# A two-layer decoder step: tables stored by GpSimd, block loads issued sooner, and the diagonal added behind the scan

## The chip, the cores and the metric

The kernel runs on one core of one Trainium2 chip. The metric is the device time of one execution in microseconds (us); lower is better. Times of the kernel before come from three executions and from one more view, the profile, which is one execution recorded instruction by instruction.

## The reference, cut to what matters

One inference step of a two-layer decoder for 512 prompt tokens and 8 x 8 sample tokens, with a width of 1024, in float32.

```python
for layer in range(2):
    x = x + mixer[layer](rmsnorm(x))          # layer 0: attention, layer 1: S5 state space
    x = x + hier_moe(rmsnorm(x))              # top 2 of 32 experts, FF = 128
y = rmsnorm(x)

# mixer 1, per group g of 16 channels with 64 complex states:
h[l] = abar * h[l-1] + bbar @ u[l]            # lax.associative_scan over positions
y[l] = Re(c @ h[l]) + d * u[l]
out  = (gelu(y) @ w_a) * sigmoid(gelu(y) @ w_b)
```

The expert layer gathers the tokens of each expert, runs `silu(x @ w_gate) * (x @ w_up) @ w_down`, and adds each token's two weighted results to x.

## The kernel before

Each engine has its own program, written out by hand, and semaphores set the order between them. There is no planner. A phase ends when four engines (TensorE, VectorE, ScalarE, GpSimd) have called `end_phase` (L312): each drains, adds one to `phase_done` and waits for all four. SP is not part of it. SP's program (L366 to L542) is one queue of DMA issues with waits between them; what stands behind a wait on SP is issued only when that wait is over. ScalarE and GpSimd also issue DMAs.

**Phase 3: output projection of attention, router logits, and preparation of the state-space layer.** TensorE multiplies with w_o tile by tile (L1725). VectorE adds to X, normalizes, and between the tiles builds the eight blocks of W (`w_block`, L1303), which SP stores to `block_scratch` (L445). GpSimd meanwhile builds two kinds of tables in two halves (L600 to L621): the rotation table ER and the decay table RHO, 16 pairs of groups at a time. It announces each half by `rot_ready`. SP stores them in `tables(half)` (L422), eight DMAs a half, inside the loop that stores W; GpSimd waits for the first half's landing (L603) before it overwrites the buffers. All of this stands on SP inside `experts(0)`, ahead of the weights of the fourth expert (L440 to L450).

**Phase 4: layer 0's experts** (`moe`, one in each engine's program). The 32 experts are worked off in 16 pairs. Weights go through 11 slots of SBUF, 1.5 MB each, in the order ORDER0; `experts(layer)` (L432) issues gate and up weights of each expert and, one pair behind, the down weights. A slot is free for the next expert when TensorE has released the pair before in it. GpSimd gathers the tokens of a pair from `xn_scratch` by an indirect DMA (L632) and scatters the results to `y_scratch` (L641). VectorE waits in layer 0 for `rot_out` (L1395) before it writes R1, which lies over the table buffers. When the last scatter has landed (`all_stored`), SP issues `rows_back` (L488): the results go back token tile by token tile, five tiles, into four buffers; the fifth waits until the first buffer has been used. In layer 0 SP issues, ahead of the fifth tile, the loads of blocks 0 to 3 of `block_scratch` into slots 3, 4, 5 and 7 (L493), 1472 KB each. VectorE adds each tile to X, ScalarE and VectorE normalize it, and SP copies the normalized rows into AL, a layout of 72 partitions (64 of the prompt, 8 of the samples) with eight positions each (L509): the four prompt tiles first, 512 KB each, and then the sample tile, 256 KB. GpSimd's first copy of phase 5 waits for all five (L692).

**Phase 5: the state-space layer.** The 32 pairs of groups are worked off in eight blocks of four. TensorE (L1950) goes through NB + 3 rounds: in round k it transposes W and the inputs of block k (`scan_inputs`), computes the outputs of block k - 2 (`outputs`), the taps of block k (`taps`) and the chunk sums of block k (`chunk_sums`), and transposes the results of block k - 3. ScalarE copies the taps into KP (L1008, `kp_ready`) and issues the loads of blocks 4 to 7 (L1014). VectorE (L1486), for each block, builds the diagonal matrix DTMP of d (L1494), waits for `kp_ready`, adds DTMP to the taps in KP (L1498, `taps_ready`), waits for the chunk sums (`g_done`), and runs the scan: rotate, two scans, rotate back, into HB (L1500 to L1517, `h_ready`). SP (L514) waits for `taps_ready` and issues eight SBUF to SBUF copies of 64 KB, which lay the taps out as a Toeplitz matrix in TT (L519). `outputs(k)` waits for the landing of these copies and for `h_ready` (L1921).

Of the kernel before, what the change touches and what calls it, by code (L numbers as in the profile page):

```python
# [21 lines left out]
NT = 5  # L22
# [48 lines left out]
def build(nc, x_prompt, x_sample, cache_k, cache_v, st_re, st_im, norm_mix, norm_ffn, norm_final,  # L71
# [4 lines left out]
    with ctx:  # L76
# [290 lines left out]
        def _(sp):  # L367
# [53 lines left out]

            def tables(half):  # L422
                sp.wait_ge(S("rot_ready"), half + 1)
                for kk in range(NB // 2):
                    k = half * NB // 2 + kk
                    bs = slice(BP * kk, BP * kk + BP)
                    sp.dma_start(blk_d[k][:, ROT_AT:RHO_AT].rearrange("p (r g j) -> p r g j", r=2, g=BP), ER[:, :, bs, :]
                                 ).then_inc(S("rot_out"), 16)
                    sp.dma_start(blk_d[k][:, RHO_AT:W_AT].rearrange("p (g j) -> p g j", g=BP), RHO[:, bs, :]
                                 ).then_inc(S("rot_out"), 16)  # L430

            def experts(layer):  # L432
                for i in range(PAIRS + 1):
                    for e in (2 * i, 2 * i + 1) if i < PAIRS else ():
                        q = Q_M[layer] + e
                        if layer == 0 and e < RS + XS and SLOT[q] == RS:
                            sp.wait_ge(phase, NENG * 2)
                            sp.wait_ge(S("bb_out"), 32)
                            sp.dma_start(INW, in_d).then_inc(S("ins_in"), 16)
                        if layer == 0 and e < RS + XS and SLOT[q] == RS + 2:  # L440
                            for k in range(NB):
                                if k == 4:
                                    tables(0)
                                sp.wait_ge(S("w_ready"), k + 1)
                                sp.dma_start(blk_d[k][:, W_AT:BLK_F], WSB[:, k % 2].rearrange("p r g n -> p (r g n)")  # L445
                                             ).then_inc(S(f"vec_out{k % 2}"), 16)
                            tables(1)
                            for b in range(2):
                                sp.wait_ge(S(f"vec_out{b}"), 16 * NB)
                            sp.wait_ge(S("rot_out"), 32 * NB)  # L450
                        if e == RS + XS:
                            sp.wait_ge(S("logits"), layer + 1)
                        if e == RS + XS + 1:
                            sp.wait_ge(S(f"xn_stored{layer}"), 16 * NT)
                        if freed(q):
                            room(q, 0)
                        r = slot(SLOT[q])
                        for w, src in enumerate((w_gate, w_up)):
                            sp.dma_start(r[:, w * D:(w + 1) * D].rearrange("p (c f) -> p c f", c=KC),  # L459
                                         src[layer, e].rearrange("(p c) f -> p c f", p=P)).then_inc(S(f"ring_full{SLOT[q]}"), 16)  # L460
# [27 lines left out]
            def rows_back(layer):  # L488

                sp.wait_ge(S("all_stored"), layer + 1)  # L490
                for t in range(NT):
                    if layer == 0 and t == 4:
                        for k in range(4):  # L493
                            ring_load(Q_SSM + k, [(slot(SLOT[Q_SSM + k])[:, 0:BLK_F], blk_d[k])])
                    if t >= 4:
# [4 lines left out]

            experts(0)
            sp.wait_ge(S("ring_free"), Q_SSM)
            sp.dma_start(INS, in_d).then_inc(S("ins_in"), 16)
# [4 lines left out]
            rows_back(0)  # L508
            for t in range(NT):  # L509
                sp.wait_ge(S("xn_done"), 2 * NT + t + 1)  # L510
                rows = AL[t:PCH:4, :, :] if t < 4 else AL[PCH:NCH, :, :]
                sp.dma_start(rows, XN[0:ROWS[t], t, :]).then_inc(S("al_in"), 16)
# [33 lines left out]
        def _(pool):  # L546
# [53 lines left out]
            for half in range(2):  # L600
# [8 lines left out]
                for lv in range(1, 6):  # L609
# [10 lines left out]
                    ch(pool.tensor_tensor(o[1], t1, t2, ALU.add))  # L620
                pool.sem_inc(S("rot_ready"), 1)  # L621
            end_phase(pool, 3)
# [430 lines left out]
        def _(dve):  # L1053
# [278 lines left out]
            def moe(layer, ph):  # L1332
# [60 lines left out]
                ch(ve.tensor_copy(SDIV, SDI))  # L1393
                if layer == 0:
                    dve.wait_ge(S("rot_out"), 32 * NB)  # L1395
                ve.tensor_tensor(R1, bc(IOTA[:, 0:P].unsqueeze(1).unsqueeze(1), [P, NT, 2, P]),
# [89 lines left out]
            for k in range(NB):  # L1486
# [6 lines left out]
                dve.wait_ge(S(f"ring_full{SLOT[Q_SSM + k]}"), full(Q_SSM + k))  # L1493
                ch(ve.tensor_tensor(DTMP, bc(EYE.unsqueeze(1).unsqueeze(1), [CH, 2, BP, CH]),  # L1494
                                    bc(DCOL[:, :, gs].unsqueeze(3), [CH, 2, BP, CH]), ALU.mult))
                dve.wait_ge(S("kp_ready"), k + 1)
                v = KP[k % 2][:, :, :, 112:128]
                ve.tensor_tensor(v, v, DTMP, ALU.add).then_inc(S("taps_ready"), 1)  # L1498
                dve.wait_ge(S("g_done"), k + 1)
# [17 lines left out]
                ch(ve.tensor_copy(HF[:, :, gs], h[:, :, :, NCH]))  # L1517
                dve.sem_inc(S("h_ready"), 1)

            for n in range(2):  # L1520
# [517 lines left out]
```

## Time and profile before

| | us |
|---|---|
| three executions | 997.69, 1004.15, 1005.42 |
| median | 1004.15 |
| the profiled execution | 1005.42 |
| its span, first to last instruction | 1003.7 |

The span is split by the page into busy time of each engine: TensorE's matmuls 759.7 us, its weight loads 459.0 (they overlap the matmuls), VectorE 426.0, ScalarE 261.2, GpSimd 153.4. The phases that matter here lie at these times: phase 3 from 266 to 363 us, layer 0's experts with their return to X from 363 to 569, the state-space blocks from 569 to 671, and the gated linear unit behind them.

How to read the rows: a timeline row has its start, its duration, engine, line of the kernel, operation, what is written and read, the number of instructions merged in the row, and in brackets the idle time ahead of it and who ended it. An engine name with a q, as SPq, is its sequencer, where DMAs are issued. A row of the chain of waits has start, duration and what the chain went through; a DMA row there runs from the issue to the landing.

### The profile page before, as it was taken

The page shows a single profiled execution, that of the slowest core. Times are in us where ns is not written, and L with a number is a line of the kernel's source. Part 1 is how long each engine was busy: PE and PEld are TensorE (multiplying, and loading weights), DVE is VectorE, ACT ScalarE, POOL GpSimd, SP SyncE. Part 2 cuts the span into 40 slices and gives each one's busy share as a digit, 9 for nine tenths or more (in the row PEclk, how much of TensorE's full clock was granted, in tenths as well). Part 3 has the DMA queues.
Part 4 walks back from the last instruction along what each step waited for, and adds up shares of the span by engine and source line. Part 5 has one row for each costly group of instructions (what it writes and reads, how often), then busy time and mean ns, then how long its engine had stood idle before and what let it go on. Part 6 is the DMA issues. An engine that isn't in the chain of part 4 may idle for free.

```text
span 1003.7 us, 12208 instructions
## 1 busy us (share of the span) xinstructions
PE 759.7 (76%) x4643; PEld 459.0 (46%) x4643; DVE 426.0 (42%) x922; ACT 261.2 (26%) x554; POOL 153.4 (15%) x218
## 2 busy tenths in 40 slices
PE   4999948889899654999750088979999945999750
PEld 3344426776545343555430066744434533555420
DVE  3478675884259852121115466621011243121117
ACT  5020015553110110232213054530013420232113
POOL 1010000000396801232110021000000001222110
PEclk9999976897599955999995589979999965999885
DMA  9461116000324297999958746694040193999946
GB/s 347 117 200 61 47 71 235 1 2 1 100 87 147 102 365 283 355 409 411 405 190 359 170 98 176 125 298 175 1 167 22 42 344 118 373 410 409 406 171 241
DMA packets 74803, 201.77 MB, mean 201 GB/s; under 512 B 14808, under 2 KB 29528, under 8 KB 73688
## 3 DMA queue, kind: packets, MB, share of 16 engines
q1 hardware_dynamic: 57784, 161.77, 44.8%
q0 software_dynamic: 9696, 19.75, 5.7%
q10 hardware_dynamic: 7264, 19.46, 5.3%
q8 instruction: 38, 0.62, 0.3%
q14 instruction: 21, 0.17, 0.1%
HBM read 171.64 MB, written 39.39 MB: 210 GB/s over the span
## 4 chain that ended last, share of the span: by engine, by line
PE 50%; DMA 16%; DVE 15%; SPq 7%; ACT 6%; issue 4%; POOL 0%; PEldq 0%; DVEq 0%; POOLq 0%; ACTq 0%; PEld 0%
PE PSUM L1985 13%; PE PSUM L1582 9%; PE PSUM L1793 8%; SPq L459 4%; DMA PH<-y_scratch 4%; DMA XNT<-in_moe_w_up 3%; PE PSUM L1813 3%; DMA RING<-in_attn_w_qkv 2%; DMA PH<-in_moe_w_up 2%; PE PSUM L1781 2%; PE PSUM L1931 2%; DVE XNT L734 2%; PE PSUM L1935 2%; SPq L519 2%; DVE X L1465 2%
## 5 line engine op out<-in xcount | busy, mean ns | idle before, releaser
L1582 PE MATMUL PSUM<-RING,XNT 128*128 128x512 f32 (+2 forms) x256 | 96.2, 574 | 3.3 <-DMA RING<-in_attn_w_qkv 2.2
L1985 PE MATMUL PSUM<-PH,XNT 128*128 128x512 f32 (+1 forms) x220 | 88.1, 593 | 0.3 <-PE PSUM L1985 0.3
L632 POOL DMA_INDIRECT PH<-xn_scratch,PH x32 | 32.5, 1016 | 359.0 <-DVEq L1410 247.5
L1793 PE MATMUL PSUM<-RING,PH 128*64 128x256 f32 x384 | 77.0, 425 | 12.9 <-DMA PH<-in_moe_w_up 6.5
L1793 PE MATMUL PSUM<-PH 128*64 128x256 f32 x384 | 66.9, 407 | 9.4 <-DMA RING<-in_moe_w_up 5.8
L1441 DVE TENSOR_TENSOR PH<-PH,PSUM 128x128 f32<-128x128 f32 x32 | 9.2, 289 | 149.6 <-ACT PH L936 149.6
L1582 PEld LDWEIGHTS PSUM<-RING,XNT 128*128 128x128 f32 (+1 forms) x256 | 40.9, 179 | 54.0 <-issue 49.0
L1740 PE MATMUL PSUM<-RING,PH 128*128 128x512 f32 (+1 forms) x160 | 62.6, 593 | 0.0
L1793 PEld LDWEIGHTS PSUM<-RING,PH 128*64 128x64 f32 x384 | 45.4, 154 | 35.9 <-issue 21.1
L708 ACT ACTIVATE XNT<-X 128x1024 f32<-128x1024 f32 (+1 forms) x25 | 26.4, 1054 | 123.0 <-DVE X L1323 64.7
L1985 PEld LDWEIGHTS PSUM<-PH,XNT 128*128 128x128 f32 (+1 forms) x220 | 36.4, 180 | 47.9 <-issue 47.8
L1526 DVE TENSOR_TENSOR PH<-PSUM,PH 128x512 f32<-128x512 f32 (+1 forms) x10 | 6.9, 689 | 116.5 <-ACT PH L1040 116.5
L1793 PEld LDWEIGHTS PSUM<-PH 128*64 128x64 f32 x384 | 39.9, 147 | 28.2 <-issue 13.8
L931 ACT ACTIVATE PH<-PSUM 128x1024 f32<-128x1024 f32 x32 | 32.8, 1025 | 73.2 <-PE PSUM L1781 73.2
L1781 PE MATMUL PSUM<-IDENT,PH 128*128 128x128 f32 x256 | 38.7, 297 | 14.9 <-DMA PH<-xn_scratch,PH 14.9
L641 POOL DMA_INDIRECT y_scratch<-PH x32 | 32.0, 999 | 92.5 <-DVE PH L1436 86.7
L1781 PEld LDWEIGHTS PSUM<-IDENT,PH 128*128 128x128 f32 x256 | 32.3, 196 | 26.6 <-issue 26.6
L1985 PE MATMUL PSUM<-RING,XNT 128*128 128x512 f32 (+1 forms) x100 | 43.4, 613 | 1.3 <-ACT XNT L1018 1.3
L1436 DVE COPY PH<-PSUM 128x512 f32<-128x512 f32 x32 | 22.1, 692 | 49.6 <-PE PSUM L1813 25.8
L936 ACT ACTIVATE PH<-PSUM 128x128 f32<-128x128 f32 x32 | 8.9, 278 | 127.2 <-PE PSUM L1793 127.2
L1740 PEld LDWEIGHTS PSUM<-RING,PH 128*128 128x128 f32 (+1 forms) x160 | 26.3, 179 | 33.2 <-issue 33.2
L1793 PE MATMUL PSUM<-XNT,PH 128*64 128x256 f32 x256 | 36.3, 380 | 3.3 <-DMA XNT<-in_moe_w_up 3.3
(369 smaller groups left out, 1377.9 us busy)
## 6 DMA issues: line engine op xcount, KB each, us to landing
RING<-in_moe_w_gate SPq DMA_DIRECT2D x24, 512.0 KB
RING<-in_moe_w_up SPq DMA_DIRECT2D x24, 512.0 KB
PH<-in_moe_w_gate SPq DMA_DIRECT2D x24, 512.0 KB
PH<-in_moe_w_up SPq DMA_DIRECT2D x24, 512.0 KB
RING<-in_moe_w_down SPq DMA_DIRECT2D x24, 512.0 KB
PH<-in_moe_w_down SPq DMA_DIRECT2D x24, 512.0 KB
XNT<-in_moe_w_gate SPq DMA_DIRECT2D x16, 512.0 KB
XNT<-in_moe_w_up SPq DMA_DIRECT2D x16, 512.0 KB
```

The costliest lines, as they stand in the source:

```text
L459: sp.dma_start(r[:, w * D:(w + 1) * D].rearrange("p (c f) -> p c f", c=KC), src[layer, e].rearrange("(p c) f -> p c f", p=P)).then_inc(S(f ...
L632: pool.indirect_dma_start(out=XG[:, i % 2, :], out_offset=None, in_=xn_d[layer], in_offset=bass.IndirectOffsetOnAxis(ap=IDX[:, i:i + 1], a ...
L641: pool.indirect_dma_start(out=y_d[layer], out_offset=bass.IndirectOffsetOnAxis(ap=IDXS[:, i:i + 1], axis=0), in_=YB[:, i % 2, :], in_offse ...
L708: nc.scalar.activation(XN[0:r, t, :], X[0:r, t, :], ACT.Square, accum_out=SS[0:r, n, t:t + 1]).then_inc(S("squares"), 1)
L931: nc.scalar.activation(XGT[:, i % 2, :, :], bank(0, 2).rearrange("p b (c t) -> p (b c) t", c=4), ACT.Copy).then_inc(S("xgt_ready"), 1)
L1436: ve.tensor_copy(YB[:, b, 0:512], PSUM[:, 4 + 2 * b, :]).then_inc(S("yb_dve"), 1)
L1582: last = te.matmul(PSUM[lo:hi, b0 + col // 512, col % 512:col % 512 + n], XT[:, c, t * P:t * P + r], RING[:, c // 2, (c % 2) * QKV + col:( ...
L1740: last = te.matmul(PSUM[p0:p0 + r, 4 + 2 * (t % 2) + n, :], OT[:, c, t * P:t * P + r], slot(SLOT[q])[:, (c % 3) * D + n * 512:(c % 3) * D ...
L1781: last = te.transpose(PSUM[:, c // 4, (c % 4) * P:(c % 4 + 1) * P], xg[:, c, :], IDENT[:, :])
L1793: last = te.matmul(PSUM[m * 64:(m + 1) * 64, 2 + i % 2, 0:2 * FF], XGT[:, i % 2, c, m * 64:(m + 1) * 64], gu[:, :, c, :], start=(c == 0), ...
L1813: last = te.matmul(PSUM[m * 64:(m + 1) * 64, 4 + 2 * b + n, :], HID[:, b, m, :], r[:, 2 * D + n * 512:2 * D + (n + 1) * 512], start=True, ...
L1985: last = te.matmul(PSUM[p0:p0 + r, 2 * (i % 2) + w, :], XT[:, c, t * P:t * P + r], slot(SLOT[q])[:, (2 * (c % 3) + w) * 512:(2 * (c % 3) + ...
```

## The change

Four edits. The tables are stored by GpSimd's own DMAs, at the end of each half, and GpSimd waits for all of them before it ends phase 3; SP's `tables`, its waits, and VectorE's wait in phase 4 are gone. SP issues the loads of blocks 0 to 3 right behind layer 0's last expert weights, ahead of the input load, the state loads and `rows_back`. The copies into AL start with the sample tile, t = 4, whose wait is for all five tiles, and go on with tiles 0 to 3. VectorE builds DTMP and adds it to the taps behind the scan of the same block.

```diff
@@ SP @@
-            def tables(half):
-                sp.wait_ge(S("rot_ready"), half + 1)
-                ...
             def experts(layer):
 ...
                             for k in range(NB):
-                                if k == 4:
-                                    tables(0)
                                 sp.wait_ge(S("w_ready"), k + 1)
                                 sp.dma_start(blk_d[k][:, W_AT:BLK_F], WSB[:, k % 2].rearrange("p r g n -> p (r g n)")
                                              ).then_inc(S(f"vec_out{k % 2}"), 16)
-                            tables(1)
                             for b in range(2):
                                 sp.wait_ge(S(f"vec_out{b}"), 16 * NB)
-                            sp.wait_ge(S("rot_out"), 32 * NB)
 ...
                 sp.wait_ge(S("all_stored"), layer + 1)
                 for t in range(NT):
-                    if layer == 0 and t == 4:
-                        for k in range(4):
-                            ring_load(Q_SSM + k, [(slot(SLOT[Q_SSM + k])[:, 0:BLK_F], blk_d[k])])
 ...
             experts(0)
+            sp.wait_ge(S("rot_out"), 16 * 2 * NB)
+            for k in range(4):
+                ring_load(Q_SSM + k, [(slot(SLOT[Q_SSM + k])[:, 0:BLK_F], blk_d[k])])
             sp.wait_ge(S("ring_free"), Q_SSM)
             sp.dma_start(INS, in_d).then_inc(S("ins_in"), 16)
 ...
             rows_back(0)
-            for t in range(NT):
+            for t in [4, 0, 1, 2, 3]:
                 sp.wait_ge(S("xn_done"), 2 * NT + t + 1)
                 rows = AL[t:PCH:4, :, :] if t < 4 else AL[PCH:NCH, :, :]
                 sp.dma_start(rows, XN[0:ROWS[t], t, :]).then_inc(S("al_in"), 16)
@@ GpSimd @@
-                pool.sem_inc(S("rot_ready"), 1)
+                for kk in range(NB // 2):
+                    k = half * NB // 2 + kk
+                    bs = slice(BP * kk, BP * kk + BP)
+                    pool.dma_start(blk_d[k][:, ROT_AT:RHO_AT].rearrange("p (r g j) -> p r g j", r=2, g=BP), ER[:, :, bs, :]
+                                   ).then_inc(S("rot_out"), 16)
+                    pool.dma_start(blk_d[k][:, RHO_AT:W_AT].rearrange("p (g j) -> p g j", g=BP), RHO[:, bs, :]
+                                   ).then_inc(S("rot_out"), 16)
+            pool.wait_ge(S("rot_out"), 32 * NB)
             end_phase(pool, 3)
@@ VectorE, experts @@
-                if layer == 0:
-                    dve.wait_ge(S("rot_out"), 32 * NB)
@@ VectorE, state-space blocks @@
                 dve.wait_ge(S(f"ring_full{SLOT[Q_SSM + k]}"), full(Q_SSM + k))
-                ch(ve.tensor_tensor(DTMP, bc(EYE.unsqueeze(1).unsqueeze(1), [CH, 2, BP, CH]),
-                                    bc(DCOL[:, :, gs].unsqueeze(3), [CH, 2, BP, CH]), ALU.mult))
-                dve.wait_ge(S("kp_ready"), k + 1)
-                v = KP[k % 2][:, :, :, 112:128]
-                ve.tensor_tensor(v, v, DTMP, ALU.add).then_inc(S("taps_ready"), 1)
                 dve.wait_ge(S("g_done"), k + 1)
 ...
                 dve.sem_inc(S("h_ready"), 1)
+                ch(ve.tensor_tensor(DTMP, bc(EYE.unsqueeze(1).unsqueeze(1), [CH, 2, BP, CH]),
+                                    bc(DCOL[:, :, gs].unsqueeze(3), [CH, 2, BP, CH]), ALU.mult))
+                dve.wait_ge(S("kp_ready"), k + 1)
+                v = KP[k % 2][:, :, :, 112:128]
+                ve.tensor_tensor(v, v, DTMP, ALU.add).then_inc(S("taps_ready"), 1)
```

## Rows read from the trace of the kernel before

**Rows 1.** The page, part 4: shares of the chain that ended last, by engine.

```profile
PE 50%; DMA 16%; DVE 15%; SPq 7%; ACT 6%; issue 4%; POOL 0%; PEldq 0%; DVEq 0%; POOLq 0%; ACTq 0%; PEld 0%
```

**Rows 2.** Timeline of phase 3's end: SP, GpSimd and TensorE.

```profile
319.75 0.13 POOL L604 MEMSET PH<- 128x16 f32 x1 [9.23 <-DMA block_scratch<-PH]
...
344.93 0.32 SPq L445 DMA_DIRECT2D block_scratch<-PH  x1
...
347.81 1.27 POOL L620 TENSOR_TENSOR PH<-PH 128x512 f32<-128x512 f32 x1
...
357.10 0.33 SPq L459 DMA_DIRECT2D PH<-in_moe_w_gate  x1
...
361.54 1.92 PE L756 MATMUL PSUM<-PH,XNT 128*64 128x36 f32 x16 [0.69 <-ACT XNT L725]
```

**Rows 3.** The chain of waits at the first gather of each layer's experts.

```profile
386.07 7.01 DMA PH<-xn_scratch,PH
...
839.61 4.07 DMA PH<-xn_scratch,PH
```

**Rows 4.** Windows: length, busy us and instructions of engines, clock, DMA share, GB/s.

```profile
395.00:400.00 5.00, 3.83 (x19) 2.16 (x20) 0.00 (x0) 2.31 (x2) 1.00 (x1) 0.50 0.15 43
```

**Rows 5.** The chain of waits behind layer 0's experts.

```profile
521.40 7.48 DMA y_scratch<-PH
...
537.00 26.37 DMA PH<-y_scratch
...
569.08 7.44 DMA RING<-XNT
```

**Rows 6.** Timeline of block 7: chunk sums, addition of the diagonal, scan.

```profile
649.08 1.22 PE L1901 MATMUL PSUM<-XNT,RING 128*64 128x72 f32 x32
...
651.50 0.29 DVE L1498 TENSOR_TENSOR PH<-PH 16x128 f32<-16x128 f32 x1 [2.84 <-ACT PH L1008]
...
657.54 0.17 DVE L1517 COPY PH<-PH 128x8 f32<-128x8 f32 x1
```

**Rows 7.** The chain of waits: landing of the Toeplitz copies, blocks 2 and 7.

```profile
606.38 7.37 DMA PH<-PH
...
656.30 3.29 DMA PH<-PH
```

**Rows 8.** Timeline of TensorE: chunk sums (L1901), first outputs of blocks 0 and 7 (L1931).

```profile
579.89 2.19 PE L1901 MATMUL PSUM<-XNT,PH 128*64 128x72 f32 x32
...
590.17 1.12 PE L1931 MATMUL PSUM<-PH,XNT 128*72 128x128 f32 x4 [1.36 <-DMA PH<-PH]
...
596.88 1.22 PE L1901 MATMUL PSUM<-XNT,PH 128*64 128x72 f32 x32
...
639.60 1.22 PE L1901 MATMUL PSUM<-XNT,PH 128*64 128x72 f32 x32
...
659.64 1.13 PE L1931 MATMUL PSUM<-PH,XNT 128*72 128x128 f32 x4 [3.11 <-DMA PH<-PH]
```

**Rows 9.** One line of GpSimd, L358: issue of a direct DMA, and its landing.

```profile
L358 POOL DMA_DIRECT2D PH<-in_moe_w_router_group x2: 912/942/972, 266.6 to 626.1; - x2
...
DMA to landing us min/median/max: 4.6/6.0/7.4
```

**Rows 10.** Windows behind layer 0's experts, columns as in rows 4.

```profile
505.00:520.00 15.00, 12.71 (x86) 6.67 (x82) 2.67 (x7) 2.91 (x6) 1.29 (x2) 1.00 0.31 121
535.00:555.00 20.00, 0.00 (x0) 0.00 (x0) 13.81 (x14) 7.05 (x13) 0.00 (x0) 0.50 1.02 423
555.00:566.00 11.00, 0.00 (x0) 0.00 (x0) 2.55 (x2) 0.00 (x0) 0.00 (x0) 0.50 1.03 185
567.60:576.60 9.00, 1.97 (x8) 1.57 (x8) 6.27 (x14) 1.02 (x1) 0.00 (x0) 0.50 0.45 91
```

**Rows 11.** The chain of waits at the end of layer 1: first and last VectorE step.

```profile
979.50 1.30 DVE X L1465
...
999.07 1.28 DVE XNT L734
```

More of the change, by code:

```diff
@@ L420, in room @@
                 sp.wait_ge(S("ring_free"), j + 1)
-            def tables(half):
-                sp.wait_ge(S("rot_ready"), half + 1)
[L424 to L430, printed above, removed]
             def experts(layer):
```

## The prediction

> **What bounds the kernel now.** The page comes first: half of the chain that ended last is TensorE, the other half DMA, VectorE, the SP queue and ScalarE [rows 1]. So each place that the change touches is read in the chain and in the timelines of the engines, to see which wait ends last there.
>
> *Ahead of layer 0's experts.* GpSimd ends its second half of tables at 349.08 us, but TensorE's last router matmul runs to 363.46 and closes the phase [rows 2]. SP is behind the tables: the fourth expert's weights are issued at 357.10. From there on 24 loads of 0.524 MB are issued for the first eleven slots; at 423 GB/s [rows 10] they last 30 us, to 387 at the earliest, and the first gather falls into them: 7.01 us, against 4.07 in layer 1 [rows 3]. From 395 to 400 us the DMA engines are nearly idle, with a share of 0.15 [rows 4]: all slots are full, and the next loads wait for the first expert pair, not for bandwidth.
>
> *Behind layer 0's experts.* The last tile's rows of y_scratch are asked for at 537.00 and arrive 26.37 us later, because four block loads (6 MB) were put ahead of them. Then the last copy into AL takes 7.44 us more, and GpSimd starts at 576.5 [rows 5].
>
> *The state-space loop.* For block 7: chunk sums end at 650.30, VectorE adds the diagonal at 651.50, as soon as the taps are there, and then scans until 657.71 [rows 6]. SP issues the eight Toeplitz copies meanwhile; the last goes out at 656.3 and lands 3.29 us later [rows 7], and only then does TensorE start the outputs, at 659.64. Block 0's outputs start on such a landing too, at 590.17 [rows 8]; block 2's on one that took 7.37 us, to 613.75 [rows 7]. The scan is never what they wait for.
>
> **The change, part by part.**
>
> *Tables stored by GpSimd instead of SP.* SP loses 16 issues and its waits for the tables; weights then start behind the eighth block of W, issued at 344.93 [rows 2]. With the 3.3 us landing of the nearest SP copy [rows 7] that is 348 in place of 357.1, 9 us sooner, so the stream of preloads is over by 384, before the first gather at 386. Worth 7.01 - 4.07 = 2.9 us, which carries through the expert stage. Sooner weights bring nothing beyond it, as the gap at 395 to 400 shows.
> GpSimd gains eight issues per half. The nearest of its direct DMAs took 0.94 us to issue and 4.6 to 7.4 to land [rows 9]; I take 0.9. First half: it ends at 319.75 - 9.23 = 310.5; 7.2 us of issue and 4.6 of landing make 322.3 where the second half now starts at 319.75 [rows 2], 2.6 later. Second half: ends 351.7, issued by 358.9, landed between 363.5 and 366.3. The phase closes at 363.46 in any case, so 0 to 2.8 are seen; I take +1.
> The Trainium skill has a rule against this move (SBUF — State Buffer, "SBUF: two separate sides"): while VectorE runs a copy in its two-port mode, GpSimd can't write the descriptors of its DMAs, and DMAs issued from SP or ScalarE are immune. By that rule the time would be the third rival's below.
> VectorE's removed wait costs nothing either way, since the phase's end is behind it now. Sum: -2.9 + 1 = -1.9 us.
>
> *Block loads 0 to 3 ahead of everything behind the experts.* SP reaches them when the last expert weight is issued. Their slots are freed by pairs 11 to 13, so they can't go later than the last pair's start. The DMA share from 505 to 520 was 0.31 [rows 10]: room of 10.4 us, of the 14.3 us that 6.0 MB need at 423 GB/s. The rest, 3.9 us, runs into the last two scatters, as one of them starts at 521.40. The last one took 7.48 us already [rows 5], beside the input and state loads. I take +0.8, ends 0 and +4.
> Then the rows: the first arrive as now, at 534.4, two VectorE steps of 1.3 ahead of 537.00 [rows 5, 11]. With nothing ahead of tile 4, VectorE goes through the tiles as in layer 1, from 979.50 to 1000.35, 20.85 us [rows 11]: from 534.4 to 555.2, in place of 569.08: -13.9.
> But the AL copies are turned round: tile 4 first means that all five wait for the last norm. Before, three of them (1.5 MB) ran under the wait for tile 4: 11.0 us at a DMA share of 1.03 and only 185 GB/s, of which tile 4's rows (0.5 MB at 423 GB/s) are 1.2. The last two, 0.75 MB, took from 567.6 to 576.5, 8.9 us, with a mean share of 0.45 [rows 10]. All five behind each other: 9.8 + 8.9 = 18.7 us; at the better rate of the last two (0.45 x 9 = 4.05 busy us for 0.75 MB, so 8.1 for 1.5) 17.0; and 2 less if the small copy's tail is covered by the others. Between 14 and 19, I take 17: GpSimd starts at 572.2 in place of 576.5, -4.3, between -7.3 and -2.3. Sum: -4.3 + 0.8 = -3.5 us.
>
> *Diagonal added behind the scan.* The addition, and with it SP's copies, now waits for the chunk sums, the scan (651.8 to 657.7, 5.9 us [rows 6]), the small product (0.3) and itself (0.3), with 0.3 of gaps: 6.8 us from the end of the chunk sums. From the addition's end to the landing block 7 takes 4.5 us of issue and 3.3 more (651.8 to 659.6 [rows 6, 7]), block 0 about 8.1; I take 8.0, so 14.8 us from chunk sums to landing. From the start of the outputs of block k to the end of the chunk sums of block k + 2 are 7.9 us when TensorE comes out of a wait (590.17 to 598.10 [rows 8]). So two blocks cost 14.8 + 7.9 = 22.7 us, 11.4 a block; now a block takes 9.5 (649.08 - 639.60 [rows 8]). Block by block, today's start in brackets: outputs 0 at 582.1 + 14.8 = 596.9 (590.17). Outputs 2 at 596.9 + 22.7 = 619.6, and 2.5 more because one of ScalarE's block loads gets in between, as it does now (7.37 against 3.29 [rows 7]: 4.1, part of it behind the issue): 622.1 (613.75). Outputs 4, with such a collision again, at 647.3; outputs 6 at 670.0, since the last block load is through. Outputs 7: chunk sums 6 end at 647.3 + 7.9 = 655.2, chunk sums 7 one of today's periods later, 664.7, and 14.8 makes 679.5 (659.64). That is +19.9, I take +20. Lowest: only the first block's delay (6.7) and the last one's (its addition 5.6 us later) are seen, +12. Highest: a full collision, 4.1, in two more pairs, +28. Without any collision it is +15.
>
> On the collision the Trainium skill says (DMA: Bandwidth & Descriptors, "Queues, rings and completion order") that a DMA engine takes turns between queues, a packet at a time. Taken for turns between single rows of a load, this would give the sum without a collision; the 7.37 us landing is the measurement, and I go by it.
>
> **Sum.** -1.9 - 3.5 + 20 = +14.6 us. The profiled execution took 1005.42 us, a span of 1003.7 and 1.7 around it; it is 1.3 over the median shown, 1004.15. On the median: 1018.8, so **1019**.
>
> **Rivals.**
> *The loop is paced by the scan.* If outputs really wait for h_ready, the scan's earlier start (651.82 to 650.36, 1.5 us a block, for seven blocks) gains 10 us, and with the other parts 1004.15 - 5.4 - 10 = 989, faster. For it: addition and scan are one serial piece of VectorE. Against: the waits at 590.17 and 659.64 are released by the DMA [rows 8]. It decides if the copies land within 10 us of the chunk sums. Chance 0.08.
> *The loop hides most of it.* TensorE works two blocks ahead; if only the first delay (6.7) survives, the sum is +1.3: 1005. For it: most blocks' outputs don't wait now. Against: block 7's wait 3.11 us for a landing that the change puts 5.6 later [rows 8]. Chance 0.17.
> *Tables late.* If VectorE's work beside it holds each of GpSimd's eight issues of the second half for as long again, the phase closes 7.5 us later: 1026. For it: VectorE is at work until the phase's end, and no GpSimd issue of today lies beside so much of it. Against: the DMAs that GpSimd issues now take under 1 us each [rows 9]. Chance 0.05.
> *High ends.* Two more full collisions and scatters 4 late: -1.9 - 0.3 + 28, 1030. Chance 0.1.
> The forecast keeps 0.6.
>
> **How the numbers follow.** The forecast's own bounds: low -2.9 - 7.3 + 15 = +5, high -0.1 - 0.3 + 24 = +24 (one more full collision), so 1009 to 1028; with the second rival the range is 1003 to 1028. A difference of 1%, 10 us, is about what a measurement of this kernel tells from none. Faster by over 1%: 0.08. Within: the second rival and a little of the forecast's low end, 0.2. Slower: 0.72.
>
> **What would show it.** Expert weights issued from about 348; a first gather near 4 us; the wait for tile 4's rows gone from the chain, and GpSimd's wait for the AL copies ending some 17 us behind the last norm; in the loop, outputs 0, 2, 4, 6 and 7 released by the landing, and outputs 0 and 7 some 83 us apart, now 69.5. The forecast is wrong if outputs 4 and 6 find their copies landed, or if the five AL copies together take as little as 7 us.

## The result and the profile after

The changed kernel takes 1028.58 us (median of 4, 1028.32 to 1032.33), the kernel before beside it on the same chip 1003.32. The ratio is 1.027, with a 95% interval of 1.024 to 1.031. The prediction said 1019, with a range of 1003 to 1028: the direction held, the loss is 25.3 us in place of 14.6, and the time lies just above the range. The profiled execution of the changed kernel took 1028.61 us.

The page of the profile, first its head, then part 4 (the chain by engine) and the outputs' group of part 5 (busy us, mean ns, idle time ahead and its releaser):

```profile
span 1026.9 us, 12213 instructions
...
PE 49%; DVE 18%; DMA 15%; SPq 6%; ACT 5%; issue 4%; POOL 0%; DVEq 0%; PEldq 0%; POOLq 0%; PEld 0%; ACTq 0%
...
L1922 PE MATMUL PSUM<-PH,XNT 128*72 128x128 f32 x128 | 25.7, 334 | 27.5 <-DMA PH<-PH 27.5
```

Against [rows 1] VectorE's share of the chain has grown from 15 to 18%: scans that ran beside TensorE are now in series with it. And TensorE sat idle for 27.5 us ahead of its outputs, all of it for the landing of the Toeplitz copies.

To say where the 23.2 us between the two spans lie, both traces are cut at the same eight events. Each row is a difference of two start or end times in the timelines, in us. (The medians are 25.3 apart; the profiled execution of the kernel before, 1005.42, was its longest, so the spans differ by less.)

| stretch | before | after | difference |
|---|---|---|---|
| start to first output projection | 269.0 | 266.9 | -2.1 |
| to the close of phase 3 | 94.6 | 99.6 | +5.0 |
| to the first gate and up product | 32.7 | 29.3 | -3.5 |
| experts, to the last down product | 123.5 | 123.7 | +0.2 |
| to the first addition to X (scatters, rows) | 14.6 | 20.3 | +5.7 |
| to the end of the last norm | 34.7 | 20.8 | -13.8 |
| to GpSimd's first copy (AL copies) | 7.6 | 15.8 | +8.2 |
| state-space loop, to the gated linear unit | 94.5 | 117.1 | +22.5 |
| rest | 332.5 | 333.4 | +0.9 |

The first row is no effect of the change: nothing in it is touched, and a kernel below whose only edit lies in the loop also had 267.2. The loop is the loss; everything else together is about nothing.

Chain of waits and timeline behind the experts of the changed kernel: two scatters, the first rows, the copies into AL; then TensorE's starts of outputs 0, 2, 4, 6 and 7.

```profile
511.32 9.19 DMA y_scratch<-PH
522.13 11.52 DMA y_scratch<-PH
533.96 5.76 DMA PH<-y_scratch
564.97 11.26 DMA RING<-XNT
```

```profile
597.70 1.13 PE L1922 MATMUL PSUM<-PH,XNT 128*72 128x128 f32 x4 [9.96 <-DMA PH<-PH]
...
623.86 1.13 PE L1922 MATMUL PSUM<-PH,XNT 128*72 128x128 f32 x4 [5.61 <-DMA PH<-PH]
...
651.42 1.13 PE L1922 MATMUL PSUM<-PH,XNT 128*72 128x128 f32 x4 [6.08 <-DMA PH<-PH]
...
674.53 1.13 PE L1922 MATMUL PSUM<-PH,XNT 128*72 128x128 f32 x4 [4.32 <-DMA PH<-PH]
...
684.27 0.66 PE L1922 MATMUL PSUM<-PH,XNT 128*72 128x128 f32 x4 [1.50 <-DMA PH<-PH]
```

The 26.37 us wait for tile 4's rows [rows 5] is gone. The last scatter takes 11.52 us where it took 7.48 [rows 5]. Each second block's outputs now stand on a landing, where block 4's and 6's did not wait before: 0 to 7 are 86.6 us apart, before 69.5 [rows 8].

### The profile page after: what moved, and what is told of

Its sections match the earlier page's. It is cut to its first block, busy times and chain, and to the rows that moved or that the text cites. A ratio compares the mean times of both kernels' runs of the same rounds, so it can differ in the third digit from the quotient of the medians.

```text
span 1026.9 us, 12213 instructions
## 1 busy us (share of the span) xinstructions
PE 762.3 (74%) x4643; PEld 461.0 (45%) x4643; DVE 424.9 (41%) x922; ACT 261.4 (25%) x554; POOL 164.1 (16%) x234
## 4 chain that ended last, share of the span: by engine, by line
PE 49%; DVE 18%; DMA 15%; SPq 6%; ACT 5%; issue 4%; POOL 0%; DVEq 0%; PEldq 0%; POOLq 0%; PEld 0%; ACTq 0%
PE PSUM L1976 12%; PE PSUM L1573 9%; PE PSUM L1784 8%; PE PSUM L1804 3%; SPq L445 2%; DMA RING<-in_attn_w_qkv 2%; DMA y_scratch<-PH 2%; PE PSUM L1772 2%; DMA PH<-in_moe_w_up 2%; DVE XNT L727 2%; DMA RING<-in_moe_w_up 2%; DVE X L1456 2%; SPq L505 2%; DMA XNT<-in_moe_w_up 2%; DMA PH<-PH 2%
## 5 line engine op out<-in xcount | busy, mean ns | idle before, releaser
L625 POOL DMA_INDIRECT PH<-xn_scratch,PH x32 | 32.7, 1022 | 365.2 <-DVEq L1401 258.0
L1784 PEld LDWEIGHTS PSUM<-RING,PH 128*64 128x64 f32 x384 | 45.3, 155 | 36.3 <-issue 21.6
L924 ACT ACTIVATE PH<-PSUM 128x1024 f32<-128x1024 f32 x32 | 32.8, 1026 | 69.5 <-PE PSUM L1772 69.5
L634 POOL DMA_INDIRECT y_scratch<-PH x32 | 32.1, 1002 | 95.3 <-DVE PH L1427 94.6
L1922 PE MATMUL PSUM<-PH,XNT 128*72 128x128 f32 x128 | 25.7, 334 | 27.5 <-DMA PH<-PH 27.5
L1772 PEld LDWEIGHTS PSUM<-IDENT,PH 128*128 128x128 f32 x256 | 32.3, 196 | 23.1 <-issue 23.1
```

What stands on the lines that cost most here:

```text
L625: pool.indirect_dma_start(out=XG[:, i % 2, :], out_offset=None, in_=xn_d[layer], in_offset=bass.IndirectOffsetOnAxis(ap=IDX[:, i:i + 1], a ...
L634: pool.indirect_dma_start(out=y_d[layer], out_offset=bass.IndirectOffsetOnAxis(ap=IDXS[:, i:i + 1], axis=0), in_=YB[:, i % 2, :], in_offse ...
L924: nc.scalar.activation(XGT[:, i % 2, :, :], bank(0, 2).rearrange("p b (c t) -> p (b c) t", c=4), ACT.Copy).then_inc(S("xgt_ready"), 1)
L1772: last = te.transpose(PSUM[:, c // 4, (c % 4) * P:(c % 4 + 1) * P], xg[:, c, :], IDENT[:, :])
L1784: last = te.matmul(PSUM[m * 64:(m + 1) * 64, 2 + i % 2, 0:2 * FF], XGT[:, i % 2, c, m * 64:(m + 1) * 64], gu[:, :, c, :], start=(c == 0), ...
L1922: te.matmul(PSUM[0:NCH, 6 + w, g * P:(g + 1) * P], U[:, 2 * pr + w, :], TT[:, k % 3, w, g, :], start=True, stop=False)
```

## The experiments

The theory after the result: the loop alone carries the loss, by a round trip (chunk sums, scan, addition, issue, landing) that two blocks pay once; the other three edits each have a gain and a loss of like size. Rivals: the edits lose something only together; the loop loses by collisions with ScalarE's block loads, and not by the order.

### One edit at a time

**The diagonal behind the scan, alone.**

```diff
                 dve.wait_ge(S(f"ring_full{SLOT[Q_SSM + k]}"), full(Q_SSM + k))
-                (DTMP, wait for kp_ready, addition)
                 dve.wait_ge(S("g_done"), k + 1)
 ...
                 dve.sem_inc(S("h_ready"), 1)
+                (DTMP, wait for kp_ready, addition)
```

> The kernel before with one edit: the diagonal is added behind the scan. Theory: the loop is paced by chunk sums, scan, addition, eight copies and their landing, two blocks a turn, and carries 22.5 us of the change by itself: 1003.3 + 22 = 1025. Rival (the loop costs less than forecast and the rest of the excess lies elsewhere): +13, 1016.

Measured: 1028.71 us, ratio 1.026 (1.022 to 1.030). The loop took 118.5 us, outputs 0 start 21.6 us behind GpSimd's first copy (before 13.5), outputs 0 to 7 are 87.7 apart. All of the loss, and of the other stretches only the start (-1.8) and the norms (-0.7) moved by more than 0.4.

**The tables stored by GpSimd, alone.**

```diff
-                            tables(1)
...
-                pool.sem_inc(S("rot_ready"), 1)
+                for kk in range(NB // 2):
+                    pool.dma_start(blk_d[k][:, ROT_AT:RHO_AT] ..., ER[:, :, bs, :]).then_inc(S("rot_out"), 16)
+                    pool.dma_start(blk_d[k][:, RHO_AT:W_AT] ..., RHO[:, bs, :]).then_inc(S("rot_out"), 16)
+            pool.wait_ge(S("rot_out"), 32 * NB)
```

> The kernel before with one edit: GpSimd stores the tables, weights start sooner. Theory: the last tables land some 12 us after their issue because the weights fill the DMA engines, the phase closes 5 us later, and the first gather gives 3 back: +2, 1005. Rival (as forecast): -2, 1001. If the experts' last weight also lands 8 us sooner by this edit, as in the trace of after, -6: 997.

Measured: 1002.02 us, ratio 1.000 (0.998 to 1.003). Phase 3 closes 99.0 us behind its first output projection (before 94.6), and the first gate and up product comes 29.3 behind the close (32.7): +4.4 and -3.5, nothing in sum.

**The block loads ahead of the rows, alone.**

```diff
-                    if layer == 0 and t == 4:
-                        for k in range(4): ring_load(...)
 ...
             experts(0)
+            for k in range(4): ring_load(...)
             sp.wait_ge(S("ring_free"), Q_SSM)
```

> The kernel before with one edit: blocks 0 to 3 are loaded right behind the last expert weights; the AL copies keep their order. Theory: the wait for tile 4's rows goes (-13.9), and the last scatters land 5 to 12 us later behind the block loads: between -9 and -2, 998. Rival (scatters hardly touched, as forecast): -13, 990.

Measured: 996.12 us, ratio 0.993 (0.989 to 0.997). The first addition to X comes 20.5 us behind the last down product (before 14.6), the last norm 20.8 behind that (34.7), GpSimd 7.6 behind the norm: +5.9 and -13.8. This part of the change is a gain by itself.

**The AL copies with tile 4 first, alone.**

```diff
-            for t in range(NT):
+            for t in [4, 0, 1, 2, 3]:
                 sp.wait_ge(S("xn_done"), 2 * NT + t + 1)
```

> The kernel before with one edit: the AL copies start with tile 4, so all five wait for the last norm. Theory: last norm to GpSimd's start takes 15.6 us as in after in place of 7.4: +8, 1011. Rival (copies behind each other are covered or cheap): +2 or less.

Measured: 1007.78 us, ratio 1.004 (1.001 to 1.006). GpSimd starts 15.7 us behind the last norm, in place of 7.6: +8.1, of which the median shows 4.7 (the norms' stretch is 2.5 us shorter in this trace). In the profiled execution, 1001.31 us, the loop took only 87.5 us; why is told below.

### Three edits together, and the loop without collisions

**The change without the loop's edit** (the three diffs above in one kernel).

> The change without its fourth edit: tables stored by GpSimd, blocks 0 to 3 loaded ahead of everything behind the experts, AL copies with tile 4 first; the diagonal is added ahead of the scan, as before. Theory (the loop carries all of the loss, and the other three edits cancel each other): the phase closes 4 to 5 us later and a shorter gather gives 3 to 4 back, the first addition to X is 5 us later and the last norm 8 to 9 us earlier, and the wait behind the last norm is 15 us in place of 7.5; the state-space loop takes 94 us from GpSimd's first copy to the gated linear unit. The time is within 4 us of the kernel before, near 1003. Rival (the edits of the block loads have a loss of their own that shows only together, by scatters, late rows and late AL copies): 1008 or more, with a loop of 94 us all the same. Second rival (the loop's loss in the changed kernel came from when its blocks and copies arrive, not from the addition): the loop takes over 105 us here.

Measured: 1003.22 us, ratio 1.002 (0.999 to 1.005), the loop 93.5 us. The stretches are those of the changed kernel (+5.0, -3.5, +5.9, -13.8, +8.2), and they cancel each other; no loss shows only in company.

**ScalarE's block loads cut to 64 columns**, in the order of before and with the diagonal behind the scan.

```diff
-                        act.dma_start(slot(SLOT[q])[:, 0:BLK_F], blk_d[k + 2]).then_inc(...)
+                        act.dma_start(slot(SLOT[q])[:, 0:64], blk_d[k + 2][:, 0:64]).then_inc(...)
```

> The kernel before, with ScalarE's loads of blocks 4 to 7 cut to their first 64 columns (the tables and W of these four blocks are therefore stale, and what is computed from them is too; all instructions stay). It is the base for the next kernel. If ScalarE's block loads hold up the Toeplitz copies, the landing of 7.4 us for block 2 becomes 3.3 as for block 7, and the loop is 3 to 8 us shorter than 94.5 us: 995 to 1000. If they don't, it takes 94.5 and the time is 1003.

> The same cut of ScalarE's loads of blocks 4 to 7 to 64 columns, with the diagonal added behind the scan. Theory (the order alone costs two blocks 22.7 us, 14.8 from chunk sums to landing and 7.9 back, and collisions come on top): the loop is 15 us longer than in the kernel with the cut and the old order, 103 to 106 us; outputs 0, 2, 4, 6 start 22 to 23 us apart. Rival (no collisions, the round trip itself is longer than I summed): the difference to the kernel with the cut and the old order is the same 22 to 24 us as with full loads, and outputs 0, 2, 4, 6 stay 25 to 27 us apart.

Measured: 997.18 us (ratio 0.996, 0.994 to 0.998) and 1021.86 (1.021, 1.018 to 1.025). The loops took 87.2 and 110.5 us: 7.3 and 6.6 to 8 less than with full loads, and still 23.3 apart. So the rival is right on the size of the difference, and the theory nearly so on the pace. The computed values of blocks 4 to 7 are wrong in these two kernels, as their tables and W are not loaded; the instructions are all there. TensorE's outputs in the kernel with the cut and the new order (blocks 0, 2, 4, 6):

```profile
597.61 1.13 PE L1931 MATMUL PSUM<-PH,XNT 128*72 128x128 f32 x4 [9.07 <-DMA PH<-PH]
...
620.94 0.82 PE L1931 MATMUL PSUM<-PH,XNT 128*72 128x128 f32 x4 [3.09 <-DMA PH<-PH]
...
645.04 1.02 PE L1931 MATMUL PSUM<-PH,XNT 128*72 128x128 f32 x4 [3.35 <-DMA PH<-PH]
...
667.57 1.13 PE L1931 MATMUL PSUM<-PH,XNT 128*72 128x128 f32 x4 [4.31 <-DMA PH<-PH]
```

They stand 23.3, 24.1 and 22.5 us apart; my sum was 22.7, and against the full old loop of 94.5 us the 110.5 are +16, as the prediction had it without any collision (+15). What was wrong in my expectation is its base. In the kernel with the cut and the old order (blocks 0, 2, 4, 6):

```profile
587.99 0.66 PE L1931 MATMUL PSUM<-PH,XNT 128*72 128x128 f32 x4 [1.83 <-DMA PH<-PH]
...
606.72 0.60 PE L1931 MATMUL PSUM<-PH,XNT 128*72 128x128 f32 x4
...
625.70 0.60 PE L1931 MATMUL PSUM<-PH,XNT 128*72 128x128 f32 x4
...
642.14 0.60 PE L1931 MATMUL PSUM<-PH,XNT 128*72 128x128 f32 x4
```

Between blocks 0 and 7 there is no idle time for a landing: without collisions the old loop takes 9.5 us a block, and 7 from block 5 to 6. The collisions are in both kernels and stand outside the difference: about 7 us each in the traces, and 4 to 5 us by the ratios (0.996 against 1; 1.021 against 1.026).

A full block load does not always cost this. The kernel with tile 4 first has full loads and a loop of 87.5 us: in its profiled execution blocks 1 to 5 stand 9.2 to 9.5 us apart, with no late landing between, where the kernel before had 13.0 at block 2. In three others with the old loop (tables alone, tables held back, early loads alone) it was block 1 that came 13.8 to 13.9 us behind the one before, and the three edits together had block 2 late again (13.1), with tile 4 first too. So the order of the AL copies does not decide it; what does was not shown. That the loads are the cause of the late landings rests on the two kernels with the cut, in whose traces no copy took over 4.1 us to land.

**Half of the Toeplitz copies issued by GpSimd**, with the diagonal behind the scan: is it SP's issuing that makes the round trip long? (The kernel also has other semaphores for the landings, and GpSimd now copies the inputs of block k + 2 behind its share of block k's copies.)

```diff
-                for sh in range(L):
+                for sh in range(0, L, 2):
                     sp.dma_start(TT[CH * sh:CH * sh + CH, k % 3] ...
 ...
+                pool.wait_ge(S("taps_ready"), k + 1)
+                for sh in range(1, L, 2):
+                    pool.dma_start(TT[CH * sh:CH * sh + CH, k % 3] ...
```

> The diagonal added behind the scan, as in the change and alone, and of the eight Toeplitz copies of a block the four odd ones issued by GpSimd, beside SP's four. Theory (with the late addition the loop is one round trip of chunk sums, scan, addition, issue, landing and outputs for each two blocks): the issue takes 2.3 us in place of 4.5, so outputs 0 starts 2.2 us sooner and each two blocks take 2.2 us less; the loop takes 109 us in place of 118.5, and the whole 1019. Rival (GpSimd's copies are issued and land later than SP's, 4.6 us at the least in the rows of before): the loop stays at 116 us or more, 1026 and up.

Measured: 1031.91 us, ratio 1.031 (1.026 to 1.035), the loop 121.5. The rival has the time right, but not its reason: in the median GpSimd's copies land 4.0 us behind their issue, SP's 5.4. Timeline of block 0, VectorE's addition, GpSimd's four issues, TensorE's outputs:

```profile
587.95 0.29 DVE L1527 TENSOR_TENSOR PH<-PH 16x128 f32<-16x128 f32 x1
...
588.54 2.24 POOL L701 DMA_DIRECT2D PH<-PH  x4 [10.53 <-DVE PH L1527]
...
596.03 1.13 PE L1940 MATMUL PSUM<-PH,XNT 128*72 128x128 f32 x4 [2.92 <-DMA PH<-PH]
```

The last of the eight goes out 2.4 us behind the addition's end and not 4.6, and the outputs start 7.8 us behind it, just as in the changed kernel (589.87 to 597.70). The windows of these 7.8 us (length, busy us and instructions of five engines, clock, DMA share, GB/s), first with the split, then in the changed kernel:

```profile
588.20:596.00 7.80, 1.22 (x8) 1.01 (x8) 7.42 (x15) 2.23 (x4) 3.29 (x5) 0.53 0.66 67
```

```profile
589.90:597.70 7.80, 0.00 (x1) 0.00 (x1) 6.29 (x14) 0.30 (x1) 0.00 (x0) 0.59 0.55 67
```

The 0.5 MB come to 67 GB/s on the mean of the window, whoever issues them. What holds them to that was not tried. The pairs with a collision grew to 28.8 and 28.0 us (27.0 and 27.7 with SP alone). One thing did get shorter: the addition ends 6.8 us behind block 0's chunk sums, in place of 8.4, since no copy of GpSimd runs beside the scan there; the section on the prediction comes back to it.

### The other two terms that were off

**The fourth expert's weights held back until the tables have landed**, tables stored by GpSimd (the diff is against the kernel with that edit alone).

```diff
                                 sp.wait_ge(S(f"vec_out{b}"), 16 * NB)
+                            sp.wait_ge(S("rot_out"), 32 * NB)
```

> Tables stored by GpSimd as in the change (its other three edits left out), but SP issues the fourth expert's weights only when the tables of both halves have landed, as it did before. Theory (the tables' 12.6 us wait at the phase's end is the share of the DMA engines that the sooner weights take, not GpSimd's issuing): the second half lands within 8 us of its last issue, and phase 3 closes 94.5 to 96 us behind its first output projection, as before, in place of 99.6; the first gather is at 6 to 7 us again. The whole is within 3 us of the kernel before. Rival (GpSimd's descriptors or its queue are slow in themselves): the phase closes 99 us or more behind its first output projection even with the weights held.

Measured: 1000.1 us, ratio 0.998 (0.994 to 1.001). Phase 3 closes 93.9 us behind its first output projection, so the 4.4 us are gone, and the first gate and up product is 32.7 behind the close, so the gain is gone too. The first gather takes 6.96 us again. Landings of GpSimd's RHO stores in the changed kernel (L612), and here (L614):

```profile
L612 POOL DMA_DIRECT2D block_scratch<-PH x8: 562/565/565, 309.5 to 352.1; - x8
...
DMA to landing us min/median/max: 3.6/6.5/12.6
```

```profile
L614 POOL DMA_DIRECT2D block_scratch<-PH x8: 565/565/565, 311.6 to 354.2; - x8
...
DMA to landing us min/median/max: 2.5/3.6/4.9
```

Issued alike, 0.57 us each; the weights make the difference in landing, 12.6 against 4.9 at the longest (12.4 with the tables' edit alone).

**The block loads behind tile 4's rows**, in place of ahead of them.

```diff
-                    if layer == 0 and t == 4:
-                        for k in range(4): ring_load(...)
 ...
             rows_back(0)
+            for k in range(4): ring_load(...)
```

> The kernel before, with the loads of blocks 0 to 3 put behind the rows of tile 4 in place of ahead of them; AL copies in the old order. Theory (the 26 us wait for tile 4's rows is nothing but the 6 MB ahead of them): the first addition to X stays where it is, the last norm ends some 14 us earlier, and GpSimd starts 7 to 9 us behind it, as before, because the 6 MB are through by the time the last AL copy is issued. 990, 13 less than before. Rival (the block loads then stand ahead of the AL copies and hold these up instead): the wait behind the last norm grows by as much as the norm gains, up to 12 us, and the time is 997 or more.

Measured: 998.56 us, ratio 0.997 (0.995 to 1.000). Here the rival is right. The last norm ends 20.9 us behind the first addition, but then the chain has

```profile
555.36 19.63 DMA RING<-XNT
```

The 6 MB and the AL copies now share one queue, and GpSimd starts only 19.8 us behind the norm: +12.2, against the 13.8 that the norms gain.

**Two blocks early, two behind the AL copies**, and the same with the Toeplitz copies split (diff of the first against the kernel before; old AL order, tables and diagonal as before):

```diff
             experts(0)
+            for k in range(2): ring_load(...)
             sp.wait_ge(S("ring_free"), Q_SSM)
 ...
                 sp.dma_start(rows, XN[0:ROWS[t], t, :]).then_inc(S("al_in"), 16)
+            for k in range(2, 4): ring_load(...)
```

> The kernel before with another order of the block loads alone: blocks 0 and 1 ahead of the input load and the rows, blocks 2 and 3 behind the five AL copies, which stay in the old order. Theory: 3 MB fit beside the last pair, so the first addition to X is 0 to 2.5 us late (all four made it 5.7 late); the rows of tile 4 and the AL copies have nothing ahead of them, so the last norm ends 20.8 us behind the first addition and GpSimd starts 7.5 us behind that, at 563 in place of 576.6. 990, the best so far. Rival (blocks 2 and 3, 3 MB that land from 565 on, collide with block 0's Toeplitz copies): the loop is 4 to 8 us longer, 995 to 998.

> As the kernel before it in this list, and GpSimd issues four of each block's eight Toeplitz copies. With the addition ahead of the scan only blocks 0 and 7, and those that a block load falls on, wait for a landing, so the halved issue gives 2 us at block 0, 2 at block 7 and up to 2 at block 2: 4 to 6 us less, 985. Rival (the loop is bound by TensorE and ScalarE, and GpSimd's copies land later than SP's last one): no gain, or up to 3 us of loss.

Measured: 990.43 us, ratio 0.990 (0.986 to 0.994), and 989.55, 0.988 (0.985 to 0.992). The chain of the first behind the experts:

```profile
509.78 8.87 DMA y_scratch<-PH
520.27 6.10 DMA y_scratch<-PH
526.68 5.67 DMA PH<-y_scratch
553.25 9.02 DMA RING<-XNT
```

The scatters cost 1.4 us (15.95 from the last down product to the first addition, before 14.55), the norms end 13.8 us sooner, the AL copies take 9.2. The rival, a collision of blocks 2 and 3 with block 0's copies, did not come: the loop took 90.1 us, less than before. Both beat the kernel before by 11 to 12 us. The split gives nothing here that can be measured, as with the diagonal behind the scan.

## Why the prediction was right and wrong, step by step

**What held.** The order of the loop is the change's main effect, and the wait for the landing is its form: outputs 0, 2, 4, 6 and 7 are released by it, as forecast. A collision-free pair was summed at 22.7 us and measured 22.5 to 24.1. The norms take 20.8 us from the first addition to X, as forecast (20.85), and GpSimd starts 15.8 us behind the last norm (I took 17, between 14 and 19). The shorter gather is worth 3.5 us (2.9). One sum on the way to it is off: 387 less 9 is 378, not the 384 at which the preloads were to be over. In the trace the DMA share falls from 1.02 to 0.16 at 386 us, and the gather stands behind that:

```profile
389.00 3.53 DMA PH<-xn_scratch,PH
```

**Tables: "I take +1" for the close of the phase, measured +5.0.** The issuing was cheaper than my 0.9 us, at 0.56 to 0.76 each, and the last one went out near 352.7, not 358.9. But the landing was taken from [rows 9], 4.6 to 7.4 us, two DMAs of another place. I had moved the weights to 348 myself, which puts them beside the tables, and had them in the sum only as a gain for the gather. Timelines of GpSimd's last issue, and of VectorE's first step of the next phase:

```profile
352.13 0.56 POOL L612 DMA_DIRECT2D block_scratch<-PH  x1
```

```profile
366.52 0.09 DVE L1326 MEMSET PH<- 128x32 f32 x1 [12.61 <-POOLq L314]
```

The wait is for GpSimd's wait for its tables. The kernel that held the weights back took both the loss and the gain away, which shows the cause. The third rival, issues held up by VectorE's work, did not come: the eight issues took 5.1 us in all beside it. The Trainium skill's rule (SBUF — State Buffer, "SBUF: two separate sides") is about a copy of VectorE in its two-port mode; from 347.57 to 352.69 VectorE ran additions, a scaling and a reciprocal and no copy, so the trace neither bears the rule out nor speaks against it.

**Scatters: "+0.8", measured +5.7.** The room was reckoned as a total: 10.4 us of idle DMA time in 505 to 520, so that only 3.9 us ran over. The window of the changed kernel over the same time:

```profile
505.00:520.00 15.00, 12.33 (x82) 6.39 (x78) 2.55 (x6) 2.78 (x5) 1.67 (x2) 1.00 1.02 423
```

The room was used in full, and yet the scatters in it grew: the one at 511.32 takes 9.19 us, the one at 522.13 11.52, and the rows behind them 5.76. So a total that nearly fits says little of a transfer inside it, and my upper end, +4, was too low as well. With half of the bytes (two blocks) it was +1.4.

**The loop: "+20", measured +22.5.** It splits in three: from GpSimd's first copy to outputs 0, +7.8 us where I had +6.7; from outputs 0 to 7, 86.6 us where I had 82.6; and from outputs 7 to the gated linear unit, 9.2 us where it was 11.5 and I had no change.
The start: timeline of block 0, VectorE and GpSimd.

```profile
583.10 1.04 POOL L681 COPY PH<-RING 72x1024 f32<-72x1024 f32 x1 [3.33 <-PE PSUM L1880]
...
583.17 1.25 DVE L1490 TENSOR_TENSOR PH<-PH 128x256 f32<-128x256 f32 x1
...
584.34 0.41 DVE L1491 TENSOR_TENSOR PH<-PH 128x256 f32<-128x256 f32 x1
...
587.80 1.29 POOL L681 COPY PH<-RING 72x1024 f32<-72x1024 f32 x1 [3.66 <-PE PSUM L1880]
...
588.22 0.89 DVE L1503 COPY PH<-PH 128x8 f32<-128x8 f32 x1
...
589.58 0.29 DVE L1509 TENSOR_TENSOR PH<-PH 16x128 f32<-16x128 f32 x1
```

From the chunk sums' end at 581.51 to the addition's end at 589.87 are 8.4 us, where block 7's rows gave 6.8: two VectorE steps that began beside a copy of GpSimd took 1.25 us in place of 0.41, and 0.89 in place of 0.17. Block 7, from which the scan was priced, has no such copy beside it. The kernel with the split copies confirms it: there GpSimd's next copy stands behind the addition, and chunk sums to addition take 6.8 us in block 0 too (581.43 to 588.24).
The pairs: 26.2, 27.6, 23.1 and then 9.7 us, against 25.2, 25.2, 22.7 and 9.5. I took 2.5 us for each of two collisions; against the kernel with the cut loads (23.3, 24.1, 22.5) they were 2.8 and 3.5, and the rest is in the clean pairs: in blocks 2 and 4, with a GpSimd copy beside the scan (at 608.81 and 635.90), the addition ends 7.4 to 7.6 us behind the chunk sums, in block 6, without, 6.8 as summed. The landing of block 4's copies is the longest:

```profile
644.75 6.63 DMA PH<-PH
```

The tail: outputs 7 ran at 0.66 us a group, at a granted clock of 1.00, behind a wait of only 1.50 us, where before they ran at 1.13 for 5.3 us at a clock of 0.50, behind 3.11 [rows 8]. The windows of the two, before and after:

```profile
659.60:664.90 5.30, 5.26 (x28) 3.71 (x28) 0.00 (x0) 0.00 (x0) 0.00 (x0) 0.50 0.97 354
```

```profile
684.20:689.00 4.80, 4.72 (x48) 3.39 (x48) 0.00 (x0) 0.00 (x0) 0.00 (x0) 1.00 1.00 358
```

Outputs 7 took 7.2 us in all before (659.64 to 666.80) and 4.8 after (684.27 to 689.06): that is the 2.4 us I did not have. The other traces have it too: from outputs 7 to the gated linear unit it is 9.2 us in the two other kernels with the late addition and SP's copies alone (waits of 1.1 and 1.7 us), and 10.6 to 11.7 in those with the addition ahead of the scan (waits near 3). For the sum it is luck: without it the loop would have been 5 us off and not 2.5.
The rival "the loop hides most of it" fell: each pair pays. The rival "paced by the scan" fell too: no start of outputs was released by VectorE.

**In sum:** the forecast had -1.9, -3.5 and +20. Measured were +1.5, +0.1 (5.7 - 13.8 + 8.2) and +22.5, so 24.1 in place of 14.6; with -2.1 of the start and +1.1 elsewhere that is, rounding apart, the 23.2 between the spans. The mechanism of the loop was right. What failed are the sizes of three terms, none of them priced with what the change puts beside it: the tables' landing (the close of phase 3, +1 taken, +5.0 measured), the scatters beside the block loads (+0.8 taken, +5.7 measured), and the loop's start and pairs (+6.7 and +13.1 taken, +7.8 and +17.1 measured). Three others erred the other way, the gather by 0.6 us, the AL copies by 1.2 and the loop's tail by 2.4; they hid part of the misses.

## What to carry to other kernels

A wait that is moved behind a long step costs once per turn of the loop that it closes, not once in all: follow it round until it meets itself, and take its base from blocks that nothing disturbs. When a change starts a stream of large loads sooner, price every small transfer that then runs beside it from a row where it did meet such a stream; bytes that fit in total don't say that a small transfer keeps its latency. And when four edits go in together, run each alone: here one gained 7 us and one lost 26, and a better order of the gaining one gave 11.

## What the runs showed of the hardware

- A small copy between SBUF partitions, behind or beside a 1.5 MB load of another queue, can land 3 to 4 us later: 7.37 us in place of 3.29 [rows 7], and 6.63 in the changed kernel. The loop of before took 94.5 us with full loads and 87.2 with loads of 64 columns; but with full loads another kernel's took 87.5, so it does not come each time.
- Block 0's eight Toeplitz copies take 7.8 us from the addition to TensorE's start, whether the last one goes out 4.6 us behind the addition (SP alone) or 2.4 us (SP and GpSimd). By the Trainium skill (DMA: Bandwidth & Descriptors, "Issuing engines are not separate DMA queues") a second issuer brings no DMA engines of its own; the trace agrees, with 67 GB/s in both windows.
- A VectorE step with two inputs in SBUF took 1.25 us beside a copy of GpSimd, and 0.41 without. The Trainium skill (SBUF — State Buffer, "Who interferes with whom") has such a step and a GpSimd instruction that reads SBUF block each other; the rows agree: 583.17 + 1.25 ends 0.3 us behind the end of GpSimd's copy at 584.14.
- GpSimd's direct DMAs to block_scratch were issued in 0.56 to 0.76 us each, where the two router loads of before had 0.94.
